# The half swap of the rotary embedding: VectorE's shuffle in place of a matmul, for three of four heads

## The edit

For q and k of heads 1 to 3 of the latents, the units qr and kr leave TensorE's list. VectorE swaps the halves itself, by a shuffle within each 32 partitions, on the bf16 copy seen as 256 columns of f32; it writes into the memory of `t2`, so that the multiplication by the cosine waits until the sine's has read it. The signs move from the swap matrix to the sine table. The rotation is put into VectorE's list one step after the projection's unit. Window attention and head 0 keep the matmul, without signs.

```diff
+    sign = np.where(np.arange(64) % 32 < 16, -1.0, 1.0)
+    c["sinT"] = _bf(np.tile((np.sin(ang) * sign).T, (2, 1)))
...
+SWAP16 = [(i + 16) % 32 for i in range(32)]
...
             for b in range(self.nblk):
-                u += [("q", h, b), ("k", h, b), ("qr", h, b), ("v", h, b), ("kr", h, b)]
+                if h:
+                    u += [("q", h, b), ("k", h, b), ("v", h, b)]
+                else:
+                    u += [("q", h, b), ("k", h, b), ("qr", h, b), ("v", h, b), ("kr", h, b)]
...
                 s.units.append(part[0])
+                if self.shuffled(part[0]):
+                    self.steps[s.i + 1].units.append((part[0][0] + "r",) + part[0][1:])
...
+    def shuffled(self, u):
+        return self.sample and u[0] in ("q", "k") and 0 < u[1] < SIDE
...
     dve.wait_ge(M.path_loaded, M.path_loaded.at("s"))
-    dve.wait_ge(M.psum_full, M.psum_full.at(name))
+    if lay.shuffled(src):
+        turned = bufs["t2"].bitcast(BF16)[:, 0:512]
+        dve.wait_ge(M.dve_wrote, M.dve_wrote.n)
+        dve.e.stream_shuffle(turned.bitcast(F32), bufs["qpre"][lay.copies[src] % 2].bitcast(F32), SWAP16).then_inc(
+            M.dve_wrote.up(name + ("turn",)), 1)
+    else:
+        turned = M.psum.bank(name)
+        dve.wait_ge(M.psum_full, M.psum_full.at(name))
     dve.wait_ge(M.dve_wrote, M.dve_wrote.n)
-    dve_tt(M, dve, name, bufs["t1"], M.psum.bank(name), bufs["sinT"][:, tok], ALU.mult)
+    dve_tt(M, dve, name, bufs["t1"], turned, bufs["sinT"][:, tok], ALU.mult)
+    if lay.shuffled(src):
+        dve.wait_ge(M.dve_wrote, M.dve_wrote.n)
```

More of the change, by code:

```diff
@@ L115, in make_consts @@
         for i in range(16):
-            rm[o + 16 + i, o + i] = -1.0
+            rm[o + 16 + i, o + i] = 1.0
             rm[o + i, o + 16 + i] = 1.0
-            rm[o + 48 + i, o + 32 + i] = -1.0
+            rm[o + 48 + i, o + 32 + i] = 1.0
             rm[o + 32 + i, o + 48 + i] = 1.0
@@ L128, in make_consts @@
     c["cosT"] = _bf(np.tile(np.cos(ang).T, (2, 1)))
-    c["sinT"] = _bf(np.tile(np.sin(ang).T, (2, 1)))
+    sign = np.where(np.arange(64) % 32 < 16, -1.0, 1.0)
+    c["sinT"] = _bf(np.tile((np.sin(ang) * sign).T, (2, 1)))
     ka = np.arange(128)[:, None]
@@ L880, in pe_scores @@
         mine = [u for u in lay.order if u[1] in ((h,) if h < 4 else (4, 5)) and u[0] in ("q", "k", "qr", "kr", "kt", "ck")]
+        mine = [u for u in mine if not lay.shuffled(u)]
         wait_all(pe, M.act_wrote, [(g,) + u for u in mine if lay.by_act(u)])
```

## The computation

```python
def apply_rope(x, cos, sin):
    ...
    x1a, x1b, x2a, x2b = jnp.split(x, 4, axis=-1)      # 64 channels: four parts of 16
    rot = jnp.concatenate([-x1b, x1a, -x2b, x2a], axis=-1)
    return x * c + rot * s

def diff_attention(q, k, v, lam):      # 4 heads, each two q/k pairs of 64 and values of 128
    ...
        s = jnp.einsum('bqhcd,bkhcd->bhcqk', qblk, k).astype(jnp.float32) * scale
        p = jax.nn.softmax(s, axis=-1)
        w = p[:, :, 0] - lam * p[:, :, 1]
        return jnp.einsum('bhqk,bkhd->bqhd', w.astype(v.dtype), v)

# mixer_layer, latent tokens; 4 layers; rope_a is only theirs, context tokens have none
        k_all = jnp.concatenate([apply_rope(ka, cos_a, sin_a), kc_a...], axis=1)
        oa = diff_attention(apply_rope(qa, cos_a, sin_a), k_all, v_all, lam)
```

## The kernel as it stood

| | |
|---|---|
| time, median of 3 runs | 3441.04 us (3440.97 to 3443.39) |
| profiled execution, span of its slowest core | 3442.8 us (page: 3442.4 us) |
| PE (matmul) busy | 3081.2 us, 90% |
| ACT busy | 2011.3 us, 58% |
| DVE busy | 1617.0 us, 47% |
| swap matmuls (L834), whole kernel | 176, of which 96 are of heads 1 to 3 |
| mean granted TensorE clock | 0.957 to 0.963 over the cores |
| chain that ended last | PE 73%, DVE 9%, ACT 8%, issue 5%, DMA 4% |

### Profiler output for the unedited kernel

How to read it: one execution, slowest core, us unless ns; L and a number is a source line. 1 busy time by engine, 2 the same in 40 slices (tenths; PEclk the granted TensorE clock), 3 DMA queues, 4 the chain that set the end, 5 groups by cost and what they waited for, 6 DMA issues and landing times.

```text
span 3442.4 us, 70370 instructions; the slowest of 8 cores (3432.6 to 3442.8 us)
## 1 busy us (share of the span) xinstructions
PE 3081.2 (90%) x26864; PEld 1798.0 (52%) x26864; DVE 1617.0 (47%) x4040; ACT 2011.3 (58%) x2660; POOL 220.5 (6%) x272
## 2 busy tenths in 40 slices
PE   4988999998899999979999998999997979888887
PEld 3545566545466654445566454555554645445464
DVE  2254554444555545354544526554455353535345
ACT  3536777652677775257779334777855445445353
POOL 0100000001000000100000010000000101010010
PEclk6999999999999999999999999999998999899897
DMA  9411113225111122411113241111014645456372
GB/s 205 57 28 24 25 24 50 40 30 75 24 24 16 25 36 39 68 20 21 22 24 51 39 66 12 12 12 15 14 39 138 90 69 72 80 66 102 39 111 68
DMA packets 285494, 169.86 MB, mean 49 GB/s; under 512 B 168560, under 2 KB 276464, under 8 KB 283120
## 3 DMA queue, kind: packets, MB, share of 16 engines
q0 software_dynamic: 228544, 99.11, 24.4%
q1 hardware_dynamic: 56624, 66.27, 6.0%
HBM read 230.88 MB, written 33.55 MB: 77 GB/s over the span
## 4 chain that ended last, share of the span: by engine, by line
PE 73%; DVE 9%; ACT 8%; issue 5%; DMA 4%; SPq 1%; DVEq 0%; ACTq 0%; POOLq 0%
PE ps L558 31%; PE ps L927 18%; PE ps L890 10%; PE ps L815 10%; ACT arena L1028 6%; DVE arena L1380 4%; DVE arena L1393 2%; DMA ndv<-arena 2%; ACT arena L1032 1%; PE ps L834 1%; DVE mixT L1380 1%; DMA arena<-dfts 1%; PE ps L590 1%; PE ps L855 1%; DVE xT L1388 0%
## 5 line engine op out<-in xcount | busy, mean ns | idle before, releaser
L1028 ACT ACTIVATE arena<-ps 128x1024 bf16<-128x1024 f32 (+2 forms) x1438 | 1374.6, 1017 | 428.7 <-PE ps L890 374.6
L927 PE MATMUL ps<-arena 128*128 128x129 bf16 (+1 forms) x11232 | 869.5, 219 | 74.8 <-DVE arena L1393 28.6
L927 PEld LDWEIGHTS ps<-arena 128*128 128x128 bf16 x11232 | 619.6, 98 | 417.4 <-issue 408.4
L890 PE MATMUL ps<-arena 64*128 64x512 bf16 (+3 forms) x3168 | 555.5, 365 | 48.9 <-ACT arena L1028 37.5
L815 PE MATMUL ps<-hT,wblk 128*128 128x512 bf16 x1792 | 440.5, 387 | 12.6 <-DVE arena L1380 4.8
L558 PE MATMUL ps<-wblk,hT 128*128 128x128 bf16 (+1 forms) x4608 | 411.2, 248 | 27.9 <-DVE arena L1380 13.2
L558 PEld LDWEIGHTS ps<-wblk,hT 128*128 128x128 bf16 x4608 | 352.9, 100 | 62.3 <-issue 32.7
L558 PE MATMUL ps<-hT,wblk 128*128 128x512 bf16 x1536 | 348.6, 390 | 40.7 <-DVE hT L1479 37.0
L1380 DVE TENSOR_TENSOR arena<-arena 128x512 bf16<-128x512 f32 (+2 forms) x498 | 340.5, 686 | 81.4 <-DMA ngt<-norm_g_fm 29.9
L1393 DVE COPY arena<-ps 128x387 f32<-128x387 f32 (+4 forms) x396 | 193.3, 526 | 379.9 <-PE ps L927 194.8
L558 PE MATMUL ps<-mixT,wblk 128*128 128x512 bf16 x1536 | 345.4, 386 | 11.2 <-DVE mixT L1388 9.8
(11 more groups left out here) (83 smaller groups left out, 1817.5 us busy)
## 6 DMA issues: line engine op xcount, KB each, us to landing
wblk<-w_in POOLq DMA_DIRECT2D x112, 256.0 KB, 6.0
wblk<-w_ada POOLq DMA_DIRECT2D x24, 1024.0 KB, 8.9
wblk<-w_in POOLq DMA_DIRECT2D x16, 1024.0 KB, 9.3
arena<-dfts SPq DMA_DIRECT2D x16, 1024.0 KB, 7.5
wblk<-w_out POOLq DMA_DIRECT2D x16, 1024.0 KB, 9.4
arena<-xs SPq DMA_DIRECT2D x16, 512.0 KB, 9.2
ys<-arena SPq DMA_DIRECT2D x16, 512.0 KB, 5.9
ndk<-arena SPq DMA_DIRECT2D x64, 128.0 KB, 2.2
```

The source lines that it names most:

```text
L890: mm = pe.e.matmul(out=M.psum.ap[:, b0 + lane, col:col + n * 128], lhsT=KT[rows, j * 128:(j + 1) * 128], rhs=QT[rows, s.q0 + qt0 * 128:s.q ...
L927: mm = pe.e.matmul(out=acc, lhsT=et[:, lane, col + t * 128:col + (t + 1) * 128], rhs=vv, start=bank not in begun, stop=s.last, skip_group_ ...
L1028: return act.e.activation(**kw).then_inc(M.act_wrote.up(name), 1)
```

## On the chip

About level: a run takes 0.46% less time than it did.

| | before | after |
|---|---|---|
| median, same chip | 3443.39 us | 3429.08 us |
| ratio after / before | | 0.9954 (0.994 to 0.9968), about 16 us less |
| spans of the 8 cores in the profiled execution | 3432.6 to 3442.8 us | 3413.6 to 3426.6 us |
| PE busy | 3081.2 us | 3049.3 us |
| DVE busy | 1617.0 us | 1671.9 us |

Two of the five runs of the kernel after, of 3709.74 and 3786.18 us, had a lower clock on some cores; the ratio leaves them out, and the median of the other three is 3428.14 us.

The account below looks back on a forecast made before the run. The prediction took TensorE to set the pace where latent heads' attention steps run with the next head's projections between them. It summed 3441.0 - 21.1 (96 swap matmuls) + 2.5 (TensorE waiting for ScalarE) = 3422 us, range 3415 to 3431 us.

Parts of the forecast that it names:

- A matmul costs 0.22 us, and all 96 lie on the path: 21.1 us.: Latent heads' attention steps: a step with a swap matmul takes TensorE 1.10 us, 0.22 above a bare one; 21.1 us saved.
- Nothing waits for a rotation soon, so I count nothing for VectorE.: VectorE's rotations: idle half the time, so the added shuffle counts nothing, beyond a delay of accumulator copies now and then.
- the 690 ns that I allowed it: Shuffle in each VectorE rotation: no row exists; by its neighbours at most the 0.69 us of a 128x512 multiply.
- Only the longest bare runs will make TensorE wait for ScalarE, 2 to 3 us in all.: Attention steps between projections: ScalarE loses 0.07 us per bare step after some slack; TensorE waits 0.15 to 0.25 us a head.
- the 0.953 us of the forecast: ScalarE's time for a bare attention step, 5.72/6, against TensorE's 0.88 us; alone, a step would be ScalarE's.
- The way to the other side: Job ends: longer rotations delay VectorE's accumulator copies, 0.6 us at each of 48, 29 us, giving 3449 us; slower: chance 0.04.

## Afterwards

### Why the prediction was right in its number and wrong in its reasons

The forecast was 3422 us, from 3441.0 less 21.1 for the matmuls plus 2.5 for TensorE waiting on ScalarE. Measured was 3429.08 us, ratio 0.9954. That the two lie close is luck: of the 16 us gained, the nine stages of layers 0 to 2 (a stage is one head's 72 attention steps, in which the next head's projections run), which held 72 of the 96 removed matmuls, gave 0.7 us where the forecast had some 14, and the three of layer 3 gave 12.6 where it had some 5.

**The main cause** is one that the forecast hadn't in it. In layer 3 of the old kernel a rotation of k on VectorE waited for its swap matmul, and stood in front of the copies that empty the accumulators at a job's end. TensorE waited 1.87 us there, ScalarE then stood idle 3.93 us, or 5.47 us where the granted clock fell to 0.50 after the wait, instead of some 1.5 us, and a head's stage took 95.53 us where layers 0 to 2 took 91.96. The change gave the units of layer 3 other steps and took the wait for a matmul out of the rotation, and a stage came to 91.34 us: 3 x 4.19 = 12.6 us of the 16. The proof is the old kernel, matmuls and all, with an empty slot (a place in the spread that does no work) per head in layer 3, so that its units lie as in the other layers: 90.95 us a stage there, and a ratio of 0.9952, the same gain as from the whole change. Each half of the change ends this collision of rotation and copies by itself: with the steps of the changed kernel and the matmul kept a stage of layer 3 took 93.06 us, with the shuffle at the old steps 91.41.

**"A matmul costs 0.22 us, and all 96 lie on the path: 21.1 us."** About right as a size, if nothing else is added. The changed kernel without its shuffles took 90.02 us a stage in layers 0 to 2, 1.94 less than before, where 8 x 0.22 is 1.76. TensorE's scores started 1.10 us apart around a swap and 0.88 without one, in all four layers. In the distances of ScalarE's exponentials a swap showed as 0.16 us. With the matmul kept but put where the changed kernel turns its halves, one step behind its projection, it showed as 0.42 us, since it then waited for VectorE's bf16 copy. What failed is that nothing else would move: TensorE's time outside its waits fell by 2.2 us a stage in layers 0 to 2, and its waits took it back (for ScalarE from 0 to 1.86 us, for VectorE from 1.03 to 1.28).

**"Nothing waits for a rotation soon, so I count nothing for VectorE."** This step failed, and it ate the term above in layers 0 to 2. The shuffle itself is short, 447 ns, under the 690 ns that I allowed it. But VectorE takes its list in the order in which it is written: at the start of one job it began to join the two softmaxes 2.75 us after the shuffle's start, when the rotation was over. Behind the rotation stand the sums of squares, for which ScalarE stops its exponentials, and the normalized output that TensorE transposes. With shuffles a stage of layers 0 to 2 took 91.88 us, without them 90.02: 1.86 us given back of the 1.94 saved. ScalarE waited 2.20 us a stage for VectorE, 0.95 before the change and 1.29 without the shuffles. The new steps have a part in this: with the shuffle at the old steps a stage took 90.92 us, 0.96 less than in the changed kernel. That VectorE was idle half the time said nothing: at a job's start it isn't.

**"Only the longest bare runs will make TensorE wait for ScalarE, 2 to 3 us in all."** Mis-sized: 19.8 us in the 12 stages, against 1.2 before. Bare steps lose little, as the exponentials start 0.90 us apart against TensorE's 0.88; the 0.953 us of the forecast counted the last instruction's full length, and among its six exponentials one interval of 1.04 us beside a swap. In the changed kernel's stage of head 1 in layer 1 ScalarE waited 2.3 us for VectorE's squares and TensorE 1.9 us for ScalarE; without the shuffles it was 1.3 and 0.9. Over layers 0 to 2 TensorE's wait for ScalarE fell from 1.86 to 0.83 us a stage when the shuffles were left out, so more than half of it came from VectorE's work.

**The way to the other side** (a rotation ahead of the accumulator copies, 0.6 us more at every job's end, 3449 us) had the right mechanism with the sign reversed. It was the old kernel that paid for it, in layer 3, and the change took it away.

The rows were all of layer 0. They gave the price of a matmul well, and said nothing of the one layer whose stages differ.

### What to carry to other kernels

Before pricing a change from one layer, compare the lengths of the same stage in all layers: 95.5 us against 92.0 for less work was in the old trace, and was worth as much as the whole change. When work moves to an engine that is half idle, look at what stands behind it in that engine's order in the busiest microseconds, not at its mean load. And when units are spread by count, taking some out moves all the others, so the moved schedule has to be tried alone, with the work kept.

### What was not expected of the hardware

- A TensorE wait of 1.87 us in layer 3 of the old kernel was followed by a fallen granted clock (0.50) in 14 of 24 places on the eight cores, and a projection of eight 128x512 matmuls then took 3.17 to 3.51 us; in the other 10, after a wait of the same length, it took 1.89 us. What decided between them is open. After a wait of 0.73 us, with the shuffle and the old spread, it took 1.89 us.
- A shuffle of 128x256 f32 took 447 ns, against 690 ns for a multiplication of 128x512; a mask load of 14 ns stands before each.
- The cost of one and the same 512-column matmul, read from the distance of ScalarE's exponentials, ranged from 0.16 us some steps behind a projection to 0.42 us one step behind it, where it waited for the copy that it reads.
